# Dense and state space inputs split before their norm is known, u's projections ahead of B's turn, y's stores behind the first gather

**Trace summary.** One profiled execution on the slowest core, in us unless ns is written; L12 is line 12 of the kernel. 1 busy time (PEld: TensorE's weight loads), 2 busy tenths in 40 slices (PEclk: granted clock), 3 DMA queues, 4 the chain that ended last, 5 costly groups with the idle time before them and its releaser, 6 DMA issues.

```text
span 1517.8 us, 27531 instructions
## 1 busy us (share of the span) xinstructions
PE 1392.7 (92%) x10456; PEld 1248.8 (82%) x10456; DVE 1106.0 (73%) x1628; ACT 844.7 (56%) x1285; POOL 352.7 (23%) x385
## 2 busy tenths in 40 slices
PE   5997688789999889895999999999999999999994
PEld 4755337789999778885999999999999999999994
DVE  4258844575564578753889898888988898989883
ACT  2222433434433355443777777777777777777772
POOL 3122220289989301000002003012030030300000
PEclk9998689899999989996999999999999999999997
DMA  7532627335566644163799999999999999999980
GB/s 264 196 111 82 183 88 291 115 142 208 208 225 227 218 150 157 58 255 132 268 368 347 385 354 377 370 346 380 360 372 371 356 369 371 353 379 360 373 322 16
DMA packets 67772, 398.76 MB, mean 263 GB/s; under 512 B 8242, under 2 KB 29810, under 8 KB 39730
## 3 DMA queue, kind: packets, MB, share of 16 engines
q1 hardware_dynamic: 57106, 366.59, 63.6%
q0 software_dynamic: 9088, 29.37, 6.5%
q10 hardware_dynamic: 1440, 0.96, 0.2%
HBM read 379.94 MB, written 16.95 MB: 261 GB/s over the span
## 4 chain that ended last, share of the span: by engine, by line
PE 83%; DVE 9%; ACT 3%; issue 2%; DMA 1%; ACTq 0%; SPq 0%; POOL 0%; DVEq 0%; POOLq 0%
PE ps L1042 11%; PE ps L1044 11%; PE ps L1043 11%; PE ps L1066 5%; PE ps L1067 5%; PE ps L1065 5%; PE ps L554 5%; PE ps L556 5%; PE ps L555 5%; PE ps L542 4%; PE ps L873 1%; PE ps L875 1%; PE ps L874 1%; PE ps L1052 1%; PE ps L893 1%
## 5 line engine op out<-in xcount | busy, mean ns | idle before, releaser
L1043 PE MATMUL ps<-ring_lo,split 128*128 128x256 f32 x1056 | 298.2, 282 | 0.0
L1042 PE MATMUL ps<-split 128*128 128x256 f32 x944 | 268.8, 285 | 1.5 <-DVE split L2101 1.5
L1044 PE MATMUL ps<-split 128*128 128x256 f32 x944 | 268.3, 284 | 0.0
L1548 DVE TENSOR_TENSOR ring_lo<-ring,chunk_hi 128x1024 fp32r<-128x1024 f32 x100 | 142.2, 1425 | 148.5 <-ACT chunk_hi L1123 148.2
L2046 DVE TENSOR_TENSOR ring_lo<-ring,split 128x2048 fp32r<-128x2048 f32 x88 | 201.6, 2290 | 38.2 <-ACT split L1421 37.7
L1043 PEld LDWEIGHTS ps<-ring_lo,split 128*128 128x128 f32 x1056 | 201.7, 191 | 4.9
L1123 ACT CAST chunk_hi<-ring 128x1024 fp32r<-128x1024 f32 x100 | 104.7, 1048 | 180.3 <-PE ps L556 146.0
L1042 PEld LDWEIGHTS ps<-split 128*128 128x128 f32 x944 | 181.5, 192 | 6.1 <-issue 1.9
L556 PE MATMUL ps<-xn_lo,chunk_hi 128*128 128x288 f32 x608 | 183.9, 302 | 0.0
L1044 PEld LDWEIGHTS ps<-split 128*128 128x128 f32 x944 | 181.5, 192 | 0.0
L1421 ACT CAST split<-ring 128x2048 fp32r<-128x2048 f32 x88 | 169.4, 1925 | 0.0
(11 more groups left out here) (366 smaller groups left out, 3365.3 us busy)
## 6 DMA issues: line engine op xcount, KB each, us to landing
ring<-wmoe SPq DMA_DIRECT2D x132, 1536.0 KB, 8.8
arena<-wmoe SPq DMA_DIRECT2D x44, 1536.0 KB, 8.7
ring<-wpre SPq DMA_DIRECT2D x41, 1536.0 KB, 6.7
ring<-ck SPq DMA_DIRECT2D x40, 128.0 KB, 3.2
s_b<-arena POOLq DMA_DIRECT2D x8, 640.0 KB, 3.9
arena<-s_b SPq DMA_DIRECT2D x8, 640.0 KB, 4.8
arena<-cv POOLq DMA_DIRECT2D x32, 128.0 KB, 2.5
ring<-cv POOLq DMA_DIRECT2D x32, 128.0 KB, 2.9
```

Of the source, the lines that this page charges most:

```text
L1042: mm(o, xg_hi[:, e % 2, k, :], hi[:, c], start=(k == 0), stop=False)
L1043: mm(o, xg_hi[:, e % 2, k, :], lo[:, c], start=False, stop=False)
L1044: m = mm(o, xg_lo[:, e % 2, k, :], hi[:, c], start=False, stop=(k == KD - 1))
L1548: V.tensor_tensor(ring_lo[:, n % RING, w], ring[:, n % RING, w], chunk_hi[:, c % 2, :], ALU.subtract).then_inc(S["chunk_lo"], 1)
```

**Starting point.**

| | before |
|---|---|
| time, median of three (lowest to highest) | 1517.95 us (1514.96 to 1520.3) |
| profiled execution: its own time / its span | 1519.51 / 1517.8 us |
| TensorE busy | 1392.7 us (92%) |
| VectorE busy | 1106.0 us (73%) |
| ScalarE busy | 844.7 us (56%) |
| GpSimd busy | 352.7 us (23%) |
| chain that ended last | TensorE 83%, VectorE 9%, ScalarE 3%, no wait seen 2%, DMA 1% |

**Computes.**

```python
def swiglu_ffn(x, norm_g, w_gate, w_up, w_down):
    xn = rms_norm(x, norm_g)
    return (jax.nn.silu(xn @ w_gate) * (xn @ w_up)) @ w_down

def s5_layer(x, s0_re, s0_im, norm_g, w_in, a_re, a_im, log_dt, b_re, b_im, c_re, c_im, d_skip, w_glu):
    ...
    xn = rms_norm(x, norm_g)
    u = (xn @ w_in).astype(f32)
    ...
    y = y.reshape(b, t, D_MODEL) + d_skip.astype(f32) * u
    z = jax.nn.gelu(y).astype(x.dtype)
    ga, gb = jnp.split(z @ w_glu, 2, axis=-1)
    out = ga * jax.nn.sigmoid(gb)
    return out.astype(x.dtype), hr[:, -1], hi[:, -1]

def moe_ffn(x, norm_g, w_router, b_router, w_gate, w_up, w_down):
    xn = rms_norm(x, norm_g).reshape(b * t, d)
    logits = xn.astype(jnp.float32) @ w_router.astype(jnp.float32) + b_router.astype(jnp.float32)
    top_v, top_i = lax.top_k(logits, TOP_K_EXPERTS)
    ...
    for e in range(N_EXPERTS):
        h = jax.nn.silu(xn @ w_gate[e]) * (xn @ w_up[e])
        out = out + combine[:, e:e + 1] * (h @ w_down[e]).astype(jnp.float32)
```

**Modification.** Three things are changed.

The inputs of the dense and the state space layers are no longer normalised before they are split. Each block of x, times its gain, is split as soon as the projection before it has been added (`weighed_high`, `weighed_low`); the inverse root is applied to the results: to the gate's accumulator and to the hidden product in the dense layer, and to u in the state space layer, whose read-out moves from ScalarE to VectorE. The last norm sum stands behind the first gate chunk. In the dense loop the order of ScalarE's and VectorE's work is changed, and GpSimd's tables wait for the norm's sum and no longer for the scaled blocks.

In the state space layer u's first two projections run ahead of B's turns of quads 0 and 1, and the state term on VectorE (`samples_end`) follows the first spread.

In the experts' stage y's stores wait for the first gather, the gains' row has another place, and a gathered block is scaled in two halves. Semaphores, small tiles and the place of the attention output's low part are adapted.

```diff
@@ -286,13 +288,17 @@
 
     def squares(i):
 
-        return v((A_XN, D_XH, D_XH)[i], KD, T)
+        return v((A_XN, B_KV + 2 * KD * T)[i], KD, T)
+
+    def square_of(i, k):
+
+        return v(D_TMP + 512 + (k % 3) * T, T) if i == 2 else squares(i)[:, k, :]
 
     def token_squares(k):
 
         return v(M_SI + (k % 3) * T, T)
 
-    NORM_BANK = (7, 7, 5)
+    NORM_BANK = (7, 7, 3)
...
@@ -462,7 +472,7 @@
 
         for n in range(U_WO + 6, U_S5 + 5):
             load_unit(n)
-        sp.wait_ge(S["dn"], 8)
+        sp.wait_ge(S["dn_mm"], 24)
         load_b(0)
...
@@ -496,11 +506,13 @@
             sp.wait_ge(S["unit"], U_PRE - MSLOTS + f + 1)
             unit_load(f, f)
         sp.wait_ge(S["unit"], U_PRE)
+        sp.wait_ge(S["act"], 16 * ACT_STORES)
         sp.dma_start(gain_row, dr["grow"]).then_inc(S["const"], 16)
         sp.wait_ge(S["xnat"], KD)
         for i, (t0, nt) in enumerate(BLK):
             sp.dma_start(tokens[t0:t0 + nt, :], xnat[0:nt, i, :]).then_inc(S["tok"], 16)
         unit_load(MSLOTS - 1, MSLOTS - 1)
+        sp.wait_ge(S["xin"], 16)
         for i, (t0, nt) in enumerate(BLK):
             sp.dma_start(dr["y"][t0:t0 + nt, :], xnat[0:nt, i, :]).then_inc(S["out"], 16)
...
@@ -846,7 +860,6 @@
                 norm_sum(1, mch - 2)
 
         norm_sum(1, 6)
-        norm_sum(1, 7)
         for f in range(NF):
             for w in range(2):
                 c = 2 * f + w
@@ -855,6 +868,8 @@
                     pe.wait_ge(S["h"], f - 2)
                 m = project_split(ps[:, 3 * w + f % 3, 0:T], C_GU + c, 1 if c == 0 else None)
                 m.then_inc(S["gu_mm"], 1)
+                if c == 0:
+                    norm_sum(1, 7)
                 if part == 2 or c == 2 * NF - 1:
                     pe.wait_ge(S["gu_mm"], c + 1)
                     pe.sem_inc(S["unit"], 1)
@@ -879,8 +894,6 @@
             if mch:
                 norm_sum(2, mch - 1)
 
-        norm_sum(2, 7)
-
         def s_in(quad):
 
             pe.wait_ge(S["bt"], 2 * quad + 2)
@@ -945,13 +958,21 @@
                                start=False, stop=(part == 1), skip_group_check=True)
             m.then_inc(S["y_mm"], 1)
 
-        for quad in range(10):
+        norm_sum(2, 7)
+        u_chunk(0)
+        turn_b(0)
+        lag_blocks(0)
+        u_chunk(1)
+        s_in(0)
+        turn_b(1)
+        lag_blocks(1)
+        s_in(1)
+        for quad in range(2, 10):
             if quad < 8:
                 turn_b(quad)
                 lag_blocks(quad)
                 u_chunk(quad)
-            if quad >= 2:
-                s_out(quad - 2)
+            s_out(quad - 2)
             if quad < 8:
                 s_in(quad)
 
...
@@ -1014,8 +1035,7 @@
 
             def gathered_turn(e, hf):
 
-                if hf == 0:
-                    pe.wait_ge(S["xsc"], at(1, e + 1))
+                pe.wait_ge(S["xsc"], at(2, 2 * e + hf + 1))
                 if e:
                     pe.wait_ge(S["xg_lo"], at(2, 2 * (e - 1) + hf + 1))
                 for k in range(4):
...
+        eps = small[:, 0:1]
 
         def square(i, k, sem):
 
             act.wait_ge(S[sem], k + 1)
-            a(squares(i)[:, k, :], x[:, k, :], ACT.Square).then_inc(S["sq"], 1)
+            if i == 2 and k >= 3:
+                act.wait_ge(S["ss2"], k - 2)
+            a(square_of(i, k), x[:, k, :], ACT.Square).then_inc(S["sq"], 1)
+
+        def weighed_high(i, k, sem):
+
+            act.wait_ge(S[sem], k + 1)
+            to, of = xn_hi_at[:, k, :], x[:, k, :]
+            if i == 2:
+                to, of = to.rearrange("p (t i) -> p t i", t=TS), of.rearrange("p (i t) -> p t i", t=TS)
+            a(to, of, ACT.Copy, scale=gains[i][:, k:k + 1]).then_inc(S["xn_hi"], 1)
 
         def norm(i):
             if i == 0:
                 a(xn.rearrange("p a b -> p (a b)"), x.rearrange("p a b -> p (a b)"), ACT.Square).then_inc(S["sq"], KD)
+            sums = ps[:, NORM_BANK[i], 0:T]
+            if i == 2:
+                act.wait_ge(S["ss2"], KD)
+                act.wait_ge(S["h"], NF)
+                a(rstd.rearrange("p (t i) -> p t i", t=TS), sums.rearrange("p (i t) -> p t i", t=TS), ACT.Sqrt, bias=eps,
+                  scale=1.0 / D).then_inc(S["rt"], 1)
+                return
             act.wait_ge(S["ss"], i + 1)
             if i:
-                act.wait_ge(S["xn"], KD * i)
-            a(rstd, ps[:, NORM_BANK[i], 0:T], ACT.Sqrt, bias=eps, scale=1.0 / D).then_inc(S["rt"], 1)
+                act.wait_ge(S["xn"], KD)
+            a(rstd, sums, ACT.Sqrt, bias=eps, scale=1.0 / D).then_inc(S["rt"], 1)
 
         def chunk_high(c):
 
...
@@ -1303,28 +1333,28 @@
         for c in range(2, C_GU + 2):
             chunk_high(c)
             if c >= 3:
+                weighed_high(1, c - 3, "wo")
                 square(1, c - 3, "wo")
 
+        weighed_high(1, 7, "wo")
         square(1, 7, "wo")
-        act.wait_ge(S["act"], 16 * 9)
-        norm(1)
-        input_high(xn_hi_at, 1)
         for f in range(NF):
-            for w in range(2):
-                chunk_high(C_GU + 2 * f + w + 2)
-            act.wait_ge(S["gu_mm"], 2 * f + 1)
-            if f >= 2:
-                act.wait_ge(S["h"], f - 1)
-            a(sg[:, f % 2, :], ps[:, f % 3, 0:T], ACT.Silu).then_inc(S["gsil"], 1)
+            chunk_high(C_GU + 2 * f + 2)
+            if f == 0:
+                norm(1)
+            act.wait_ge(S["gr"], f + 1)
+            g = sg[:, f % 2, :]
+            a(g, g, ACT.Silu).then_inc(S["gsil"], 1)
+            chunk_high(C_GU + 2 * f + 3)
             if f:
                 hidden_high(f - 1)
         hidden_high(NF - 1)
         for c in range(C_DN + 2, C_U + 2):
             chunk_high(c)
             if (c - C_DN) % 3 == 1:
+                weighed_high(2, (c - C_DN - 4) // 3, "dn")
                 square(2, (c - C_DN - 4) // 3, "dn")
         norm(2)
-        input_high(xn_hi_at, 2)
 
         def spread(quad, taus, sem):
...
+
+        def norm(i):
+
+            inverse(i)
             for k in range(KD):
-                if steps_first:
-                    V.scalar_tensor_tensor(out=xn[:, k, :].rearrange("p (t i) -> p i t", t=TS), in0=by_step(x[:, k, :]),
-                                           scalar=gains[i][:, k:k + 1], in1=by_step(rstd), op0=ALU.mult, op1=ALU.mult
-                                           ).then_inc(S["xn"], 1)
-                else:
-                    V.scalar_tensor_tensor(out=xn[:, k, :], in0=x[:, k, :], scalar=gains[i][:, k:k + 1], in1=rstd,
-                                           op0=ALU.mult, op1=ALU.mult).then_inc(S["xn"], 1)
-                if split_too and k:
-                    low(i, k - 1, xn_hi_at)
-            if split_too:
-                low(i, KD - 1, xn_hi_at)
+                V.scalar_tensor_tensor(out=xn[:, k, :], in0=x[:, k, :], scalar=gains[i][:, k:k + 1], in1=rstd,
+                                       op0=ALU.mult, op1=ALU.mult).then_inc(S["xn"], 1)
+
+        def weighed_low(i, k):
+
+            dve.wait_ge(S["xn_hi"], KD * i + k + 1)
+            to, of, hi = xn_lo_at[:, k, :], x[:, k, :], xn_hi_at[:, k, :]
+            if i == 2:
+                to, hi = (a_.rearrange("p (t i) -> p t i", t=TS) for a_ in (to, hi))
+                of = of.rearrange("p (i t) -> p t i", t=TS)
+            V.scalar_tensor_tensor(out=to, in0=of, scalar=gains[i][:, k:k + 1], in1=hi, op0=ALU.mult, op1=ALU.subtract
+                                   ).then_inc(S["xn_lo"], 1)
 
         def chunk_low(c):
 
...
         chunk_low(1)
         s_done(3)
         dve.wait_ge(S["xn_hi"], KD)
-        V.tensor_tensor(xn_lo_at[:, :, TP:T], xn[:, :, TP:T], ao_hi[:, :, TP:T], ALU.subtract).then_inc(S["xn_lo"], KD)
+        V.tensor_tensor(ao_lo[:, :, TP:T], xn[:, :, TP:T], ao_hi[:, :, TP:T], ALU.subtract).then_inc(S["xn_lo"], KD)
         for mch in range(8):
             dve.wait_ge(S["wo_mm"], mch + 1)
+            V.tensor_tensor(x[:, mch, :], x[:, mch, :], ps[:, mch % 4, 0:T], ALU.add).then_inc(S["wo"], 1)
+            if mch == 7:
+                weighed_low(1, mch)
             chunk_low(mch + 2)
-            V.tensor_tensor(x[:, mch, :], x[:, mch, :], ps[:, mch % 4, 0:T], ALU.add).then_inc(S["wo"], 1)
+            if mch < 7:
+                weighed_low(1, mch)
         dve.wait_ge(S["act"], 16 * 9)
-        norm(1, True)
+
+        def gate_scaled(f):
+            dve.wait_ge(S["gu_mm"], 2 * f + 1)
+            V.tensor_tensor(sg[:, f % 2, :], ps[:, f % 3, 0:T], rstd, ALU.mult).then_inc(S["gr"], 1)
 
         def h_chunk(f):
             dve.wait_ge(S["gsil"], f + 1)
             dve.wait_ge(S["gu_mm"], 2 * f + 2)
-            V.tensor_tensor(hT[:, f, :], sg[:, f % 2, :], ps[:, 3 + f % 3, 0:T], ALU.mult).then_inc(S["h"], 1)
+            link(V.tensor_tensor(hT[:, f, :], sg[:, f % 2, :], ps[:, 3 + f % 3, 0:T], ALU.mult))
+            V.tensor_tensor(hT[:, f, :], hT[:, f, :], rstd, ALU.mult).then_inc(S["h"], 1)
 
         def hidden_low(g):
```

(166 more changed lines are left out.)

6 lines of the change are left out of this document (2 added, 4 removed).

**Estimate beforehand.** TensorE was taken as the limit only between the stages' entries, standing still at each for a normalisation on ScalarE and VectorE. 7 + 9 + 2.5 - 4 = 14.5, with a little for the clock 17 us saved: 1501 us, range 1490 to 1513.

**Effect.** New time over old: 0.985, so faster.

The changed kernel takes 1494.44 us (median of four, 1494.25 to 1495.01) against 1517.06 us before: 22.6 us less, ratio 0.985 with a 95% interval of 0.9831 to 0.9868. The profiled execution's span fell from 1517.8 to 1492.5 us.

A forecast was written before the change was run, and what follows sets the result against it.

The forecast's parts named there:

- Dense entry: Last output projection through first gate chunk: splitting the input before its scale is known saves 7 us of 14.7.
- the first Silu and the weight copy behind it: Dense entry: these still wait for the inverse root, so 2 us of the saving are taken back.
- about 6: Dense entry: weight copy, its subtraction and the first gate chunk remain, about 6 us.
- VectorE's two further operations for each of the 22 gate and up pairs: Dense loop: two more 288-column operations, about 0.8 us each pair, beside busy GpSimd; 3 us charged.
- the strongest way to the other side: Dense stage: VectorE beside GpSimd falls behind, 1 us for each of 22 pairs, about 1523 us; chance of slower 0.06.
- State space entry: Before the first input products: they start about 5 us earlier with 3.5 us of later projection done; 9 us saved.
- less 1 for the loop: State space loop: VectorE, busy 57.50 of 73.50 us, takes over u's scaling; 1 us charged.
- a little for TensorE's clock: Added to the 14.5 us sum for TensorE's clock after shorter pauses, making the saving 17 us.
- Gather: Experts' stage, 6.65 us in the chain: without y's stores beside it, and scaled by halves, 2.5 us less.
- two charges of 4 us together: VectorE's further work: 3 us charged in the dense loop and 1 us in the state space loop.

**Why the prediction was right, and which sizes were off.**

The main cause of the 22.6 us is that TensorE no longer stands at the entries of the dense and the state space layer while a norm is finished and the input scaled and split. With the dense entry alone put back the kernel took 1503.13 us, 8.7 more than the changed one; with the state space entry alone put back, 1507.13 us, 12.7 more; with y's stores alone put back ahead of the first gather, 1496.69 us, 2.3 more. Together that is 23.7 us, or 21.7 when each is taken against the kernel before on its own chip: the whole of the measured gain within the runs' spread. The forecast was 17 us less (1501 us, range 1490 to 1513), the measured time 1494.44.

Dense entry: 7 us were forecast, 8.7 from the norm and the split moved out of the way, less 2 that the first Silu and the weight copy behind it would take back. 8.7 were measured by putting the old entry back, 8.6 when GpSimd's tables were moved back as well. The mechanism was right, the two sizes were somewhat off. The forecast took the piece at 291.32 us for the last of the first gate chunk; it was the seventh of eight blocks, and the chunk ended at 292.58. From the weight copy to that end it was 16.0 us before (276.58 to 292.58) and is 5.8 now (277.03 to 282.85), where "about 6" was forecast: 10.2 us less. The repayment came where it was expected, but TensorE waited 1.31 us before the fourth chunk and not 2. That leaves 8.9, close to the 8.7 measured. The clock is inside these numbers: in the same 13 us TensorE went through 24 matmuls before, at a mean granted clock of 0.61 (the full 2.4 GHz counted as one), with a standstill of 5.59 us, and now goes through 83 at 1.00.

VectorE's two further operations for each of the 22 gate and up pairs: 3 us were charged. This is the term that failed. From the start of the fourth gate chunk to the first down matmul the changed kernel took 143.6 us (291.08 to 434.7), before 144.9 (299.22 to 444.1), so the loop lost nothing in the traces; the whole way from the last output addition fell by 9.5 us, no less than the entry gives. This is the net of the two operations and of the loop's new order of ScalarE's and VectorE's work, which came together; no run separates them. VectorE's busy time rose from 82.98 to 104.14 us in the same 140 us of the loop, and TensorE did 955 and 963 matmuls in them. With the gate's scaling and the product of gate and up done twice, VectorE was busy 121.01 us, that part of the loop took 145.1 us and the kernel 1497.24 us, 2.8 us more. So a cost of about the forecast's size comes only with a second helping of such work, some 20 us, and the strongest way to the other side, a microsecond for each pair, was not near even then.

State space entry: 9 us were forecast less 1 for the loop; 12.7 were measured, 12.2 between landmarks in the traces. The first input products start 11.8 us after the last down addition where they started after 17.0, so the 5 us of the forecast were right, and the second projection of u (3.5 us in the forecast) was done before them, as forecast. The rest is mostly TensorE's clock: the first input products, B's second turn and the second lag blocks took 3.5 us (524.94 to 528.41) at a granted clock of 1.00, where they had taken 6.3 (540.18 to 546.50) at 0.52, which is 2.8 us less. The forecast had this only as "a little for TensorE's clock", 2.5 us in its sum without rows behind it; the direction was reasoned, the closeness of the size was luck. The 1 us charged for u's scaling on VectorE is not to be seen: with the entry put back and the scaling left on VectorE, the stage took 104.4 us, before 103.8, and in four other traces whose code in this stage is the changed kernel's it took between 90.6 and 92.8, so 0.6 is within the scatter. Of the 12.7 us the order is worth 6.5: with B's turn put back ahead of u's projections, and the split kept, the kernel took 1500.91 us. The rest, 6.2 us, goes by difference to the split.

Gather: 2.5 us were forecast for the stores and the halves together. With the stores alone put back the gather took 6.90 us instead of 4.23 and the kernel 2.3 us more; the first half's scaling takes 0.76 us where the whole block took 1.30. From the router's choice to the first expert's first matmul the traces show 4.0 us less. This term was right; for the time of the kernel its interval overlaps that of the changed kernel.

So the saving came out 5.6 us above the 17 forecast: both entries gave more than was counted, and two charges of 4 us together, for VectorE's further work in the two loops, do not show.

What stays open: from the first expert's first matmul to the end the changed kernel's trace is 1.4 us longer (804.3 against 802.9). Six variants of the changed kernel, each with one part put back or with work added, have it too, 803.9 to 804.4 us, also the one with y's stores put back. With one trace of the kernel before beside them, it seems to come with something that none of the variants took away; scaling every expert's block in two halves is one such thing, and no run tests it. Open too are some 2 us behind the state space stage when its order alone is put back.

**What to carry to other kernels.**

A norm whose factor is constant along the contraction can be applied to the result; then its sum, root and inverse run beside the first product, and only the split of the raw input is left ahead of it. Price the pause by what TensorE gets done in the stretch, clock included, and not by its idle time alone: matmuls done and granted clock stand side by side in the same row. Extra work on an engine that is not the limit is priced by the room in the loop, and doubling it on the chip shows how much of that is left: here the first 20 us or so of further VectorE work, with the loop's order changed along with it, cost nothing that the traces show, and the second 2.8 us.

**What the runs showed of the hardware.**

Two of VectorE's new operations of the same size behave differently beside a busy GpSimd. In the changed kernel (count, then shortest, median and longest in ns, first and last start):

```profile
L1930 DVE TENSOR_TENSOR arena<-ps,arena x22: 442/452/458, 287.8 to 431.3; 128x288 f32<-128x288 f32 x22
```

```profile
L1936 DVE TENSOR_TENSOR arena<-arena x22: 457/514/1744, 291.4 to 437.2; 128x288 f32<-128x288 f32 x22
```

With one input from the accumulators it never took more than 458 ns, with both from SBUF up to 1744. The Trainium skill, "SBUF — State Buffer", section "Who interferes with whom", says that a VectorE instruction with two SBUF inputs contends with a GpSimd instruction that reads SBUF. These rows agree; GpSimd was busy 126.06 of the 140 us from 294 to 434. In the run with the dense entry put back the same kind of subtraction grew from 0.51 to 0.87 us while GpSimd worked, and stayed at 0.46 when GpSimd started later. The medians of these two kernels were the same (1503.13 and 1503.05 us), but their traced executions took 1505.58 and 1502.91 us, so whether the longer instructions lengthen the kernel is not settled.
